# A hybrid decoder layer on eight cores: another order of work at the seam, in the loop's evictions, in the first loads and in the last store

**Profile.** How to read it: one execution, slowest core, us unless ns; L and a number is a source line. 1 busy time by engine, 2 the same in 40 slices (tenths; PEclk the granted TensorE clock), 3 DMA queues, 4 the chain that set the end, 5 groups by cost and what they waited for, 6 DMA issues and landing times.

```text
span 954.1 us, 20149 instructions; the slowest of 8 cores (945.5 to 954.1 us)
## 1 busy us (share of the span) xinstructions
PE 883.6 (93%) x5939; PEld 474.6 (50%) x5992; DVE 625.3 (66%) x1088; ACT 504.6 (53%) x1137; POOL 375.6 (39%) x726
## 2 busy tenths in 40 slices
PE   2987999999999999999797999999999999999996
PEld 2644565656565656544343444444444444444442
DVE  1855676767676767648676338885288872788822
ACT  3336766666667677565664225664156650566510
POOL 5015555555444444464442124443044430344400
PEclk9998999999999999999898999999999999999998
DMA  9996352333343333499979331001220012200012
GB/s 182 169 190 156 94 138 93 94 105 105 104 105 105 105 105 104 123 160 192 169 139 194 115 133 51 7 7 45 89 95 7 7 51 77 106 7 3 7 45 110
DMA packets 33048, 92.83 MB, mean 97 GB/s; under 512 B 3504, under 2 KB 9904, under 8 KB 32944
## 3 DMA queue, kind: packets, MB, share of 16 engines
q1 hardware_dynamic: 25632, 63.77, 21.1%
q0 software_dynamic: 7312, 27.79, 18.5%
HBM read 88.68 MB, written 30.65 MB: 125 GB/s over the span
## 4 chain that ended last, share of the span: by engine, by line
PE 46%; ACT 17%; issue 11%; DVE 11%; DMA 9%; POOL 5%; ACTq 1%; DVEq 0%; POOLq 0%; SPq 0%
PE ps L1174 17%; PE ps L858 9%; PE ps L1199 8%; PE ps L1032 5%; DVE cc L1866 5%; DMA RA_win<-w_in 4%; DVE cc L1869 4%; ACT cc L1523 3%; ACT og L1348 2%; PE ps L850 2%; DMA RA_wfi<-w_fi 2%; DMA Sin<-ss 2%; ACT og L1346 2%; ACT ccS L1542 1%; ACT ff L1278 1%
## 5 line engine op out<-in xcount | busy, mean ns | idle before, releaser
L1199 PE MATMUL ps<-h2T,RA_wfi 128*128 128x512 bf16 x1280 | 292.0, 383 | 16.7 <-DVE cc L1869 10.6
L1199 PEld LDWEIGHTS ps<-h2T,RA_wfi 128*128 128x128 bf16 x1280 | 122.3, 98 | 166.0 <-issue 32.0
L858 PE MATMUL ps<-RA_win,hT 128*128 128x512 bf16 x783 | 180.7, 381 | 3.9 <-DMA RA_win<-w_in 2.0
L1866 DVE SCALAR_TENSOR_TENSOR cc<-ps,convw,cc 128x511 f32<-128x511 f32 x176 | 131.1, 745 | 35.5 <-ACT carry L1528 33.6
L1174 PE MATMUL ps<-Wfo,actT 128*128 128x512 bf16 x688 | 151.3, 379 | 0.8
L1869 DVE SCALAR_TENSOR_TENSOR cc<-ps,convw,cc 128x510 f32<-128x510 f32 x176 | 131.7, 748 | 18.7 <-DVE cc L1866 0.5
L1523 ACT ACTIVATE cc<-ps,convw 128x512 f32<-128x512 f32 x176 | 132.8, 779 | 18.9 <-PE ps L1199 18.5
L804 POOL TENSOR_TENSOR actT<-cc,sgl 128x512 bf16<-128x512 f32 x88 | 103.3, 1174 | 74.0 <-DVE cc L1869 59.2
L1493 ACT ACTIVATE sgl<-cc 128x512 bf16<-128x512 f32 x88 | 55.4, 630 | 122.8 <-POOL cc L785 102.2
L858 PEld LDWEIGHTS ps<-RA_win,hT 128*128 128x128 bf16 x816 | 77.2, 98 | 85.1 <-issue 4.3
L1174 PEld LDWEIGHTS ps<-Wfo,actT 128*128 128x128 bf16 x704 | 68.6, 98 | 82.7
(11 more groups left out here) (179 smaller groups left out, 1343.3 us busy)
## 6 DMA issues: line engine op xcount, KB each, us to landing
X<-x SPq DMA_DIRECT2D x18, 512.0 KB, 4.9
x1s<-X SPq DMA_DIRECT2D x17, 512.0 KB, 3.0
X<-x1s SPq DMA_DIRECT2D x17, 512.0 KB, 3.3
y<-X SPq DMA_DIRECT2D x17, 512.0 KB, 2.7
RA_win<-w_in POOLq DMA_DIRECT2D x8, 1024.0 KB, 27.3
Sin<-ss SPq DMA_DIRECT2D x16, 512.0 KB, 6.0
nss<-Sin SPq DMA_DIRECT2D x16, 512.0 KB, 4.9
RA_wfi<-w_fi POOLq DMA_DIRECT2D x8, 1024.0 KB, 23.2
```

The source lines that it names most:

```text
L858: ins = e.matmul(bank(bk), lhsT=hT[i % 3][:, k, :], rhs=Win[:, m, k, :], start=k == 0, stop=k == 7)
L1199: ins = e.matmul(bank(f % 4), lhsT=w, rhs=h2T[:, :, k, :], start=k == 0, stop=k == 7)
L1866: k = own.mark(e.scalar_tensor_tensor(out=cv[:, 1:512], in0=up[:, 0:511], scalar=w1, in1=cv[:, 1:512], op0=ALU.mult, op1=ALU.add))
```

**Old kernel.**

- Median of 3 runs: 955.86 us (955.54 to 966.16)
- Profiled execution: its own time: 955.68 us
- Span on its slowest core: 954.1 us (cores 945.5 to 954.1)
- TensorE matmul (PE): 883.6 us, 93%
- VectorE (DVE): 625.3 us, 66%
- ScalarE (ACT): 504.6 us, 53%
- GpSimd (POOL): 375.6 us, 39%

**Reference program.**

```python
def layer(x, pos, s_a, s_b, s_c):
    h = rmsnorm(x, w_norm1)
    q, f, i, g, qb, kb, vb, gb = split(h @ w_in)          # 8 x 512 columns
    f = lb + (1 - lb) * sigmoid(f)
    # HGRN2 heads:     S = diag(f) S + (1 - f) i^T,   o = S^T q
    # retention heads: S = gamma S + k v^T,           o = S^T q  (q, k rotated)
    oa = rmsnorm(oa) * silu(g)
    ob = groupnorm(ob) * silu(gb)
    x = x + concat(oa, ob) @ w_out
    h = rmsnorm(x, w_norm2)
    up = h @ w_ffn_in                                     # 2 x 2816 columns
    u, g = split(conv_b + causal_conv3(concat(s_c, up)))
    x = x + (silu(g) * u) @ w_ffn_out
    return rmsnorm(x, w_norm_f), new states
```

**Change tried.**

- A function `nth(k)` gives the place of tile k in the order of completion: tile 16 is now the 16th and tile 15 the 17th. The `tail(c)` functions of all engines are rearranged by it. The sample's statistics come before the seam and have a buffer of their own, and its projection goes to other PSUM banks.
- The eviction of the transposed gated output, done in two halves, signals after each half; the projection waits for the second half ahead of its fifth matmul.
- In the loop the retention gate (GB) is projected and evicted ahead of the HGRN2 gate (GA).
- At the start the loads of the fourth tile of x and the first two blocks of states each wait for one weight block less, and the load of the output weights is put behind the last input weight block.
- The last two pairs of up-weight tiles are loaded by two DMAs in the place of one.
- The last output tile is squared, scaled and stored in two halves.

```diff
@@ -251,6 +251,10 @@
     def gset(i):
         return 2 if i == 0 else (i - 1) % 2
+    def nth(k):
+
+        return {15: 17, 16: 16}.get(k, k + 1)
+
     def xslot(k):
         return (17 if k == 16 else k + 1) % 4
@@ -315,7 +319,13 @@
         return B
     def ogbank(k):
-        return O1
+        return S0 if k == 16 else O1
+
+    def ybank(k):
+        return S0 if k == 16 else O0
+
+    def mvof(k):
+        return mv[2] if k == 16 else mv[k % 2]
@@ -421,13 +431,13 @@
             n_x1 = [0] * 4
             def store_x1(k):
-                e.wait_ge(d_x1, k + 1)
+                e.wait_ge(d_x1, nth(k))
                 e.dma_start(out=x1_d[k], in_=X[xslot(k)][:]).then_inc(o_x1[xslot(k)], 16)
@@ -439,11 +449,12 @@
...
                 load_rope(i)
             e.dma_start(out=idf[:], in_=idf_d).then_inc(l_idf, 16)
-            e.wait_ge(l_win[GA], 16)
+            e.wait_ge(l_win[VB], 16)
             load_x(3)
             load_sin(0)
+            e.wait_ge(l_win[GA], 16)
+            load_sin(1)
             e.wait_ge(l_win[GB], 16)
-            load_sin(1)
             load_sin(2)
             e.dma_start(out=convw[:], in_=convw_d).then_inc(l_convw, 16)
@@ -532,7 +543,13 @@
...
                 for n in DOWN[s]:
                     e.wait_ge(d_y, r + 1)
-                    e.dma_start(out=y_d[n * 128:(n + 1) * 128, :], in_=X[XS2[r % 3]][:]).then_inc(o_y[r % 3], 16)
+                    if r < NT - 1:
+                        e.dma_start(out=y_d[n * 128:(n + 1) * 128, :], in_=X[XS2[r % 3]][:]).then_inc(o_y[r % 3], 16)
+                    else:
+                        e.dma_start(out=y_d[n * 128:(n + 1) * 128, 0:512], in_=X[XS2[r % 3]][:, 0:512]).then_inc(o_y[r % 3], 16)
+                        e.wait_ge(d_y, r + 2)
+                        e.dma_start(out=y_d[n * 128:(n + 1) * 128, 512:1024], in_=X[XS2[r % 3]][:, 512:1024]
+                                    ).then_inc(o_y[r % 3], 16)
                     if r + 3 < NT:
                         load_r(r + 3)
@@ -591,9 +608,6 @@
...
             e.memset(qz[0][:], 0.0)
             e.memset(qz[1][:], 0.0).then_inc(p_init, 1)
-            for hf in range(2):
-                e.dma_start(out=Wout[:, hf].rearrange("p k n -> p (k n)"), in_=w_out_d[:, hf * 4096:(hf + 1) * 4096],
-                            max_dma_last_dim=8192).then_inc(l_wout[hf], 16)
             def rsx(i):
                 e.wait_ge(a_sq, i + 1)
@@ -662,6 +676,10 @@
                                     ).then_inc(p_sn, 1)
             rp(0)
+            e.wait_ge(l_win[GB], 16)
+            for hf in range(2):
+                e.dma_start(out=Wout[:, hf].rearrange("p k n -> p (k n)"), in_=w_out_d[:, hf * 4096:(hf + 1) * 4096],
+                            max_dma_last_dim=8192).then_inc(l_wout[hf], 16)
             rp(2)
             rsx(3)
@@ -699,29 +717,30 @@
             def tail(c):
-                if c == 3:
+                if c == -1:
+                    mvp(16)
+                elif c == 5:
                     rs2(14)
-                elif c == 4:
-                    mvp(15)
+                elif c == 6:
                     e.wait_ge(t_o, 16)
                     e.wait_ge(t_u, 16)
                     load_wfo(0, 0, 6)
                     load_wfo(1, 9, 13)
-                elif c == 5:
-                    mvp(16)
+                elif c == 7:
+                    mvp(15)
                 elif c == 10:
-                    rs2(15)
+                    rs2(16)
                     e.wait_ge(d_og, 17)
                     load_wfo(2, 6, 9)
                 elif c == 12:
                     e.wait_ge(t_y, 34)
-                    e.dma_start(out=Wfi[:, 16:20].rearrange("p c k a f -> p c (k a f)"), in_=w_fi_d[:, 18:22],
-                                max_dma_last_dim=8192).then_inc(l_wfi[9], 16)
+                    load_wfi(8)
+                    load_wfi(9)
                     load_wfo(3, 13, 19)
                 elif c == 13:
-                    rs2(16)
-                elif c == 16:
+                    rs2(15)
+                elif c == 17:
                     e.wait_ge(t_xn2, 17)
                     e.wait_ge(o_h2, 16 * 12)
@@ -811,7 +830,18 @@
...
                         tail(c)
                 for n in DOWN[s]:
-                    yrs(r)
+                    if r < NT - 1:
+                        yrs(r)
+                    else:
+                        e.wait_ge(a_ysq, r + 1)
+                        k = own.mark(e.tensor_scalar(out=st[:, 13:14], in0=st[:, 8:9], scalar1=1.0 / 1024, scalar2=EPS,
+                                                     op0=ALU.mult, op1=ALU.add))
+                        e.wait_ge(own_p, k)
+                        e.wait_ge(a_ysq, r + 2)
+                        k = own.mark(e.tensor_scalar(out=st[:, 14:15], in0=st[:, 12:13], scalar1=1.0 / 1024,
+                                                     scalar2=st[:, 13:14], op0=ALU.mult, op1=ALU.add))
+                        e.wait_ge(own_p, k)
+                        e.tensor_tensor(out=st[:, 15:16], in0=st[:, 14:15], in1=mhalf, op=ALU.pow).then_inc(p_yrs, 1)
                     r += 1
@@ -1003,19 +1033,21 @@
             def T2(k):
-                e.wait_ge(a_xn2, k + 1)
+                e.wait_ge(a_xn2, nth(k))
+                if k >= 14:
+                    e.wait_ge(d_x1, 16)
                 e.wait_ge(d_S, min(k + 2, 16))
                 e.wait_ge(d_us, units_thru(min(k + 3, 16)))
                 if k >= 1:
-                    e.wait_ge(d_h2, k)
+                    e.wait_ge(d_h2, nth(k) - 1)
                 for j in range(8):
                     ins = e.transpose(out=eighthb(S1, j), in_=xn2[:, j * 128:(j + 1) * 128], identity=identb)
                 ins.then_inc(t_xn2, 1)
             def Pog(k):
-                e.wait_ge(d_og, k + 1)
+                e.wait_ge(d_og, nth(k))
                 if k == 16:
-                    e.wait_ge(d_x1, 16)
+                    e.wait_ge(d_S, 16)
                 for j in range(8):
                     ins = e.transpose(out=eighthb(ogbank(k), j), in_=og[:, j, :], identity=identb)
@@ -1023,13 +1055,15 @@
...
                 e.wait_ge(l_wout[hf], 16)
                 if hf == 0:
-                    e.wait_ge(a_on, k + 1)
-                    e.wait_ge(d_mv, k + 1)
-                    e.wait_ge(a_ogT, k + 1)
+                    e.wait_ge(a_on, nth(k))
+                    e.wait_ge(d_mv, nth(k))
+                    e.wait_ge(a_ogT, 2 * nth(k) - 1)
                     if k == 16:
-                        e.wait_ge(d_x1, 16)
+                        e.wait_ge(a_ogT, 2 * nth(k))
                 for j in range(8):
-                    ins = e.matmul(bank(O0 + hf), lhsT=ogT[:, j, :], rhs=Wout[:, hf, j, :],
+                    if hf == 0 and j == 4:
+                        e.wait_ge(a_ogT, 2 * nth(k))
+                    ins = e.matmul(bank(ybank(k) + hf), lhsT=ogT[:, j, :], rhs=Wout[:, hf, j, :],
                                    start=j == 0, stop=j == 7)
                 ins.then_inc(t_y, 1)
@@ -1124,8 +1158,8 @@
...
                     T1(i + 1)
                 T2(k1)
+                Pgb(i)
                 Pga(i)
-                Pgb(i)
                 PkT(i)
                 Pqk(i)
@@ -1133,30 +1167,30 @@
                 if c == 0:
                     Psc(16)
-                elif c == 1:
+                elif c == 2:
                     Pog(14)
-                elif c == 2:
+                    Pu(15)
+                elif c == 3:
                     Py(14, 0)
                     Py(14, 1)
-                    Pu(15)
-                elif c == 4:
+                elif c == 5:
                     Po(15)
                 elif c == 6:
+                    Pog(16)
+                elif c == 7:
+                    Py(16, 0)
+                    Py(16, 1)
+                elif c == 9:
                     T2(14)
-                elif c == 8:
+                elif c == 10:
                     Pog(15)
-                elif c == 9:
+                elif c == 11:
                     Py(15, 0)
                     Py(15, 1)
-                elif c == 11:
-                    Pog(16)
-                elif c == 12:
-                    Py(16, 0)
-                    Py(16, 1)
                 elif c == 13:
+                    T2(16)
+                elif c == 16:
                     T2(15)
-                elif c == 16:
-                    T2(16)
             def Pdn(s, ti, hf, nd, c):
@@ -1304,6 +1338,8 @@
             def gbx(i):
                 e.wait_ge(t_gb, i + 1)
+                if i >= 3:
+                    e.wait_ge(d_og, i - 2)
                 e.activation(out=sg[gset(i)][:, 4:8, :].rearrange("p h d -> p (h d)"), in_=bank(gbbank(i)), func=AF.Silu).then_inc(a_gb, 1)
             def ktx(i):
@@ -1351,21 +1387,21 @@
                     ins.then_inc(a_on, 1)
             def ogTx(k):
-                e.wait_ge(t_og, k + 1)
+                e.wait_ge(t_og, nth(k))
                 if k >= 1:
```

(144 more changed lines are left out.)

1 line of the change is left out of this document (added).

**Forecast.** The prediction took TensorE, busy for 93% of the span, as the bound, with its waits and the lower clock after them to be recovered: 6 + 6 + 4 + 3 + 1 = 20 us of 955.9, predicting 936.5 us, between 930 and 946.

**Effect.** The kernel now needs 0.9% less time.

| | before | after |
|---|---|---|
| Median | 955.55 us (24 runs) | 949.37 us (24 runs) |
| Ratio of the times | | 0.991, 95% interval 0.9882 to 0.9938 |
| Profiled execution: its own time | 955.68 us | 949.9 us |
| Span on its slowest core | 954.1 us (945.5 to 954.1) | 948.2 us (942.2 to 948.2) |
| TensorE matmul busy | 883.6 us | 879.3 us |

A forecast was written before the change was run, and what follows sets the result against it.

The forecast's parts named there:

- The first 400 us: Start and loop together: removed TensorE waits at the start and in the loop were forecast to be worth 7 us.
- the loop's 4 us: Loop: four matmuls cover the 5.1 us gated-output waits, swapped gates the 2.2 us eviction wait; part returns, so 4 us.
- the start's 3 us: Start: the sample's states' readout waits 6.8 us; earlier states delay gate weights, so 3 us net from postponed output weights.
- The seam's order: Mixing stage to first FFN pass: two more feature tiles before tile 15's projection return about 6 of 8 us.
- The up weights in halves: Wait of 5.9 us for the last four up-weight feature tiles: first half lands about when needed; 5 us plus 1 of clock.
- strongest way to less than 2%: Gate weights delayed by all the states gain, loop waits only move: about 12 us left, 944; within 2% had chance 0.48.
- the only net gain: Start: with the DMA engines full, only putting off the output weights gains on balance, 3 us.
- The end: Kernel end: half of the 1.06 us square is hidden and the store's first half starts early, 1 us.

**Why the prediction was wrong.**

**Main cause.** The forecast was 20 us and 6.2 us came, because only the seam paid. The seam's order and the halved up-weight load made the stretch from the first stage's last step, step 16, to the end of the first FFN pass's up projections 9.4 us shorter in the median of the eight cores, and 3.5 us of that went again in front of the first down projections. The first 400 us, forecast at 7 us, gave nothing: with their part of the change put back as it was the kernel took 948.95 us, where the changed one takes 949.37 us. The steps that failed are the loop's 4 us, the start's 3 us, and a cost that the sum did not hold, the store of the tile that is now the last.

**The seam's order: 6 us forecast, 5 to 6 came, only in part for the reason given.** The stretch from step 16 to feature tile 17 is 5.0 us shorter in the median and 6.0 us on the slowest core. TensorE's wait of 2.64 us for a convolution is gone, that for tile 15's gated output went from 3.11 to 1.15 us, and the 16 matmuls behind it from 6.14 to 3.62 us; the granted clock, 0.58 from 460 to 465 us before, is 1.00 from 430 to 525 us now. The forecast put this down to two more feature tiles between tile 15's readout and its projection; the edit makes it one more, 6 in the place of 5. What the trace shows beside it is ScalarE: before, its normalisation of tile 15, one feature tile behind the readout, stood 2.72 us for GpSimd's statistics and held up the convolutions behind it; now it comes three feature tiles behind the readout and stands 0.52 us.

```profile
451.24 1.14 ACT L1346 ACTIVATE og<-ps,mv 128x128 bf16<-128x128 f32 x4 [2.72 <-POOL mv L646]
```

```profile
464.66 1.14 ACT L1382 ACTIVATE og<-ps,mv 128x128 bf16<-128x128 f32 x4 [0.52 <-POOL mv L660]
```
No run takes the seam's order alone, so its parts are read from the trace and not shown by experiment.

**The up weights in halves: 6 us forecast, right in itself, 3.5 us of it missed behind it.** The stretch from feature tile 17 to the pass's last convolution is 4.4 us shorter in the median, 6.1 us on the slowest core, and with one load again the wait was back at 4.3 us. That kernel took 951.5 us by its ratio, so on the whole the halves are worth about 2 us: with one load TensorE stops for the up weights and then no longer for the last down weights. The Trainium skill, in "Perfetto Trace Analysis", section "DMA Optimizations", says that where the DMA engines are generally idle, splitting a DMA may let the whole task end sooner. Here they were busy (share 0.95 between 487 and 507 us, behind the request) and the split paid nevertheless, since TensorE needs the first half two feature tiles of 3.6 us ahead of the second.

The step that the forecast left out is what the new order puts last. Tile 15, a prompt tile, now ends the seam in the place of the sample's tile, and a prompt tile's normed output is stored to memory. The last down weights land on the buffer it is stored from. That store took 9.8 us in the crowded DMA engines, the weights were asked for at 513.3 in the place of 506.6 us, and TensorE, which was early, stopped for 3.6 us and then ran at the lower clock (granted 0.60 from 530 to 535 us). With a buffer of its own for that store the wait was gone on seven cores and 0.6 us on the eighth, and the kernel took 944.53 us, in the medians 4.8 us less.

**The loop: 4 us forecast, 0 came.** The argument was that TensorE is busy for 93% and that its 7.3 us of short waits would go. They did go, and waits for VectorE's state sum (6.8 us, 1.9 before) and ahead of the scores (4.9 us) came in their place. A step is a ring over three engines: TensorE's gates, ScalarE's evictions, normalisation and tanh, VectorE's scans and state sum, TensorE's state update. It closes in 23.7 us. Before, the chain that ended last in a step ran through the same stretch of ScalarE's list, and from its last eviction to TensorE's projection; the change loosened that last link, and the chain went on through VectorE, as long as it was. Steps 4 to 16 took 285.2 us before and 286.0 after. With 0.7 us taken out of ScalarE's link of the ring (four activations in one, which leaves part of the normalisation out) they took 278.9 us and the kernel 942.59 us. The forecast had named a loss of this kind as its strongest way to less than 2% ("the loop's waits only move to the next eviction") and put the time at 944 us for it; they moved to another engine's sum instead, and nothing was left of the loop's 4 us.

**The start: 3 us forecast, 0 came.** The states asked for sooner did bring step 3 forward by 3.6 us, and TensorE's waits for the input weights, which the forecast saw delayed by them, grew only from 4.6 to 5.7 us. The forecast held the output weights' delay for the only net gain; it was the loss. The DMA engines stood partly idle (share 0.54 between 65 and 70 us) until those weights were asked for, and then their load met the first store of a state block, which held up the next load for 7.7 us; with the load left where it was, for 3.5 us (the slowest core of each). ScalarE's list stood at that block's cast, and step 4 came 0.6 us later than before. With that one delay undone step 4 came 1.5 us sooner than before and the kernel took 945.50 us, in the medians 3.9 us less. The Trainium skill, in "DMA: Bandwidth & Descriptors", section "Issuing engines are not separate DMA queues", says that DMAs started by different engines run on the same 16 DMA engines and interleave. The trace agrees: the weights were GpSimd's and the store SyncE's, and the time from the store's issue to the next load's doubled.

**The end: 1 us forecast, 0.7 came.** The time from the last addition's start to the end went from 7.5 to 6.8 us.

The forecast range ended at 946 us, a gain of 10 us. Seam, up weights and end alone give 10.1 us in the median core, which would just have reached it; the 3.5 us lost behind the seam and 1.6 us by step 16, neither of them in the sum, put the time outside. (The sum of 20 us leads to 935.9 us, where the forecast gave 936.5.) With either loss undone, the late output weights or the store, it was inside (945.50 and 944.53 us).

What stays open: whether these two losses add up when both are taken away. That kernel took 945.06 us, on a chip where the kernel before took 958.19 us.

**What to carry to other kernels.**

A short wait that returns in each step of a loop is worth taking away only if no ring through other engines closes in the same time: follow the chain of waits through one whole step, and if every engine is on it, shorten a link instead, until the busy engine's own list is the longest. Whoever changes the order in which tiles finish should ask what only the new last one does (here a store) and whose buffer waits for it. A load that is put off should be laid beside the transfers that stand where it goes to, not beside those it leaves.

**What the runs showed of the hardware.**

One activation of 512 columns took 0.80 us where four of 128 took 1.52 us. A store of 256 KB took 9.8 us while the weight loads filled the DMA engines. In the kernel with both losses undone the granted clock of one die's four cores lay at 0.86 to 0.97 in seven of nine stretches of 10 us from 436 to 526 us; within them it was 0.81, which is neither of the two levels (1.00 and 0.50 of full speed in the other rows), from 444 to 446, 479 to 482 and 508 to 512 us on core 0. TensorE waited on these cores for no more than 1.0 us at a time, and the other die's four cores had 1.00 throughout; no run here says why.
